# Dealing the early gate portions three to odd and one to even steps of two attentions

## The diff under test

The table `ends` tells how many portions are done after each step. Before, the shares of steps 0 to 16 are 1, 2, 2, 2, 1, 3, 2, 2, 1, 3, 2, 2, 1, 3, 2, 2, 1, and steps 17 to 32 have 2 each; a half ends (8, 16, ... 64 portions) at steps 4, 8, ... 32. After, even steps have 1 and odd steps 3, step 32 has none, and a half ends at steps 3, 7, ... 31. The four engines read the same table.

```diff
@@ attend
         e = early.take(portions)
 
-        ends, at = [], 0
+        ends = []
         for n in range(len(turns) + 1):
-            to = portions * (n + 1) // (len(turns) + 1)
-            at = min(to, (at // KT + 1) * KT)
-            ends.append(at)
+            ends.append(min(portions, 2 * n + 2 if n % 2 else 2 * n + 1))
 
         def upto(n):
```

## The program it belongs to

```python
def block_sweep_attention(q, k, v, scale, forget_cum):
    for start in range(0, s_len, Q_BLOCK):          # Q_BLOCK = 128
        end = start + Q_BLOCK
        logits = einsum('bqhd,bkhd->bhqk', q[:, start:end], k[:, :end]) * scale
        ...                                         # mask, and forget terms in one of the two
        p = softmax(logits)
        outs.append(einsum('bhqk,bkhd->bqhd', p, v[:, :end]))
...
merged = 0
for i in range(4):
    gate = sigmoid(h @ w_gate[i] + b_gate[i])       # four 1024x1024 products
    merged = merged + gate * (branches[i] @ w_branch_up[i])
```

## Baseline

| | |
|---|---|
| time, median of 3 | 3047.07 us |
| profiled execution | 3044.68 us |
| its span | 3042.9 us |
| PE (TensorE matmul) busy | 2795.7 us, 92% |
| DVE (VectorE) busy | 1432.6 us, 47% |
| ACT (ScalarE) busy | 950.9 us, 31% |
| probabilities' exponentials | first at 627.8 us, last at 1169.5 us, 64 in two attentions |
| granted TensorE clock, mean | 0.967 of full speed |

### One profiled run, no edit

One profiled execution on the slowest core, in us unless ns is written; L12 is line 12 of the kernel. 1 busy time (PEld: TensorE's weight loads), 2 busy tenths in 40 slices (PEclk: granted clock), 3 DMA queues, 4 the chain that ended last, 5 costly groups with the idle time before them and its releaser, 6 DMA issues. The chain is left out here.

```text
span 3042.9 us, 35042 instructions
## 1 busy us (share of the span) xinstructions
PE 2795.7 (92%) x14744; PEld 2164.3 (71%) x14744; DVE 1432.6 (47%) x1633; ACT 950.9 (31%) x1294; POOL 122.9 (4%) x187
## 2 busy tenths in 40 slices
PE   6999998899989899897999999999299989998988
PEld 5867776666757676685888888887177768877776
DVE  2165443343142246836434333233747779842943
ACT  3141122243222445513323233121346622223122
POOL 0001110000000200100000100000000000000000
PEclk9989999999999999999999999999699999999999
DMA  2121001111111103612233332111220121112231
GB/s 101 42 75 37 33 30 53 56 39 36 42 54 59 44 32 125 229 51 90 83 97 97 104 94 94 47 50 43 117 83 21 49 76 56 56 35 104 101 118 69
DMA packets 64213, 214.59 MB, mean 71 GB/s; under 512 B 7512, under 2 KB 12408, under 8 KB 63168
## 3 DMA queue, kind: packets, MB, share of 16 engines
q1 hardware_dynamic: 48608, 154.52, 15.5%
q0 software_dynamic: 15456, 57.94, 5.5%
HBM read 176.78 MB, written 35.65 MB: 70 GB/s over the span
## 5 line engine op out<-in xcount | busy, mean ns | idle before, releaser
L281 PE MATMUL psum<-mixer_in,weights_parts 128*128 128x512 f32 x2112 | 504.2, 399 | 19.2 <-PEq L185 16.2
L281 PEld LDWEIGHTS psum<-mixer_in,weights_parts 128*128 128x128 f32 x2112 | 398.1, 189 | 118.6 <-issue 17.7
L425 PE MATMUL psum<-hidden,weights_parts 128*128 128x512 f32 x1536 | 437.1, 426 | 32.0 <-ACT early_gate L449 14.6
L248 DVE TENSOR_TENSOR weights_parts<-weights_raw,weights_parts 128x1024 fp32r<-128x1024 f32 (+2 forms) x195 | 211.3, 1084 | 359.4 <-ACT weights_parts L232 359.4
L425 PEld LDWEIGHTS psum<-hidden,weights_parts 128*128 128x128 f32 x1536 | 288.6, 196 | 116.8 <-issue 33.0
L281 PE MATMUL psum<-mlp_in,weights_parts 128*128 128x512 f32 x1536 | 352.3, 391 | 1.5 <-PEq L2420 1.5
L281 PE MATMUL psum<-mlp_hidden,weights_parts 128*128 128x512 f32 x1536 | 352.2, 391 | 0.0
L281 PEld LDWEIGHTS psum<-mlp_in,weights_parts 128*128 128x128 f32 x1536 | 288.4, 188 | 65.3 <-issue 2.3
L281 PEld LDWEIGHTS psum<-mlp_hidden,weights_parts 128*128 128x128 f32 x1536 | 288.5, 188 | 63.1
L281 PE MATMUL psum<-hidden,weights_parts 128*128 128x512 f32 x1200 | 279.2, 395 | 8.8 <-PEq L619 3.4
L232 ACT CAST weights_parts<-weights_raw 128x1024 fp32r<-128x1024 f32 (+2 forms) x195 | 182.3, 935 | 335.1 <-PE psum L281 253.5
(11 more groups left out here) (447 smaller groups left out, 3145.5 us busy)
## 6 DMA issues: line engine op xcount, KB each, us to landing
weights_raw<-in_w_in SPq DMA_DIRECT2D x73, 512.0 KB, 3.6
weights_raw<-in_w_mlp SPq DMA_DIRECT2D x64, 512.0 KB, 3.6
mod_weights<-in_mod_w POOLq DMA_DIRECT2D x80, 256.0 KB, 3.6
weights_raw<-in_w_gate SPq DMA_DIRECT2D x32, 512.0 KB, 3.7
gate_scratch<-early_gate SPq DMA_DIRECT2D x64, 256.0 KB, 2.0
gate<-gate_scratch POOLq DMA_DIRECT2D x32, 512.0 KB, 3.8
weights_raw<-in_w_out SPq DMA_DIRECT2D x24, 512.0 KB, 3.7
x_tokens<-in_x SPq DMA_DIRECT2D x4, 1024.0 KB, 8.1
```

The costliest lines, as they stand in the source:

```text
L248: nc.vector.tensor_tensor(c.parts[:, s, 1, 0:w], c.raw[:, s, 0:w], c.parts[:, s, 0, 0:w].bitcast(F32), ALU.subtract).then_inc(c.low_ready, 1)
L281: mm = nc.tensor.matmul(c.psum[:, bank + h, 0:cols], c.parts[:, s, wp, at], moving(k, xp, h), start=(n < halves), stop=(n >= halves * (3 * ...
L425: mm = nc.tensor.matmul(c.psum[:, bank, :], c.parts[:, s, wp, at], self.hidden[:, k, xp, h * HALF:(h + 1) * HALF], start=(k == 0 and n == ...
```

## On the chip

Change in run time: +0.61%.

The kernel got slower. After the change 5 runs gave a median of 3066.43 us (3061.62 to 3077.74), beside 3047.07 us (3045.8 to 3052.08, 5 runs) before. The ratio is 1.0061, with a 95% interval of 1.0037 to 1.0084. The profiled execution took 3077.74 us, the longest of the five, with a span of 3076.0 us.

The account below looks back on a forecast made before the run. TensorE was taken to set the attentions' pace, with almost no slack against a chain over the other engines. Terms 4.2 - 2 + 0.6 + 5.3 + 0.8 = 8.9 us an attention, 18 us for both: 3063 us, range 3052 to 3072.

Parts of the forecast that it names:

- Even steps wait for the exponential, and the values do not help them: Steps 18 to 30: seven even steps lose a portion, about 0.6 us, and stand that much longer, +4.2 us an attention.
- the odd steps behind the spread: Odd steps just behind the spread lose their 0.39 us wait, in all about -2 us for each attention.
- Even steps below 16: Even steps with shorter chains than the later ones; losing a portion was still put at +0.6 us an attention.
- The copy and the cut of ScalarE where halves end: Halves ending at odd steps: 0.7 us each at steps 4 and 12, 1.3 at 8, 16 and 24; +5.3 us.
- the 1.3 us for step 24: At step 24 ScalarE's cut of the weights lies ahead of the exponential the short even step awaits: about 1.3 us.
- Step 32 without a portion: Last step of an attention has no portion to hide the last copies: +0.8 us.
- The other side: Even steps' exponentials come earlier than read, and three portions in odd steps cover every wait behind the spread: about 3044 us; faster 0.04.

## Afterwards

### Why the prediction was right

The forecast was 3063 us (3052 to 3072), slower, by 18 us; measured were 3066.43 us, 19.4 us over the kernel before. The sum came out right, in part by luck: two of its terms were too large, two costs were missing from it (VectorE's cut and, in one attention, a start at the lower clock), and these errors nearly cancelled. (A step's time below runs from the start of the transposes before it to that of its own.)

**The main cause.** The change moved the ends of the halves from even to odd steps, and thinned the even steps, whose chain over the other engines was, from step 18 on, already as long as TensorE's work. It cost the two attentions 18.9 us. The step times of the two traces give, changed minus before, for both attentions together:

| part | us |
|---|---|
| ScalarE's copy of a half and its cut at steps 4, 8, 12, 16 | 3.7 + 3.7 |
| VectorE's cut at steps 18 and 26 (changed kernel less the one with the cut a turn later) | 2.3 + 1.5 |
| thin even steps, the other growth from 17 to 30 | 2.6 + 2.5 |
| the rest of steps 1 to 15, step 31 and the end | 0.9 + 1.6 |

Together 18.8 us, against 18.9 us for the two attentions. The ends of the halves are 11.2 us of it, the thin even steps 5.1 us. Each was also run alone. Three and one portions with the ends left at even steps took 3055.36 us (ratio 1.0033, 1.0017 to 1.0049). Two portions everywhere with the ends at odd steps took 3056.75 us (1.0037, 1.0015 to 1.0059). The attentions grew by 7.7 and 9.5 us in these, 17.1 us together. These are not the two parts of the table: the first of these kernels has 2.8 of its 7.7 us at its start, outside the thin steps counted above, and the second has two portions where the changed kernel has one or three.

**Even steps wait for the exponential, and the values do not help them.** Right. The values come behind the transposes of an even step, so they fill the odd step after it. With one portion step 20 took 3.31 us, with two 3.32 us. The forecast had +4.2 us an attention for seven even steps and -2 us for the odd steps behind the spread: 2.2 us, and measured were 2.5 to 2.6 us. It put a portion at 0.6 us, and it is 0.68 us. The odd steps 17, 21, 25 and 29 of the second attention grew by 0.24, 0.19, 0.14 and 0.14 us where a portion is 0.68 us, so they hid 2.0 us of their 2.7 us.

**Even steps below 16.** Wrong: +0.6 us was expected for standing there. Steps 6, 10 and 14 became 0.66 to 0.68 us shorter, a full portion, so their chains were still shorter than the work.

**The copy and the cut of ScalarE where halves end.** Right in kind, too large in sum: 5.3 us an attention expected, 3.7 us measured at steps 4, 8, 12 and 16. Steps 4 and 12 cost 0.68 and 0.47 us (0.7 expected), steps 8 and 16 cost 1.29 and 1.28 us (1.3 expected). The failed step is the 1.3 us for step 24, which grew by 0.14 us in the first attention and not at all in the second. There VectorE's maximum of 896 columns is done so late that ScalarE's extra work almost fits beside it: in the first attention the maximum ended at 713.08 us and the exponential began at 713.23 us. In the second, ScalarE's cut there has only 256 columns and takes 0.42 us, and ScalarE still stood idle 0.41 us for the maximum. (The cut of 1024 columns took 1.06 us; the 0.94 us of the forecast is the mean of a group of mixed widths at another line, L232.) Step 16 is the other case: its ScalarE ran without a break from the copy at 1109.22 us to the exponential at 1111.12 us, and it took 3.49 us with one portion and with two.

**VectorE's cut.** Missing from the forecast. The low part of the weights is cut by VectorE (1.22 us at step 18) two turns after a unit's end. With the end at an odd step the cut falls just before the mask of an even turn. With it put back by one turn and nothing else changed, step 18 fell from 4.21 to 3.07 us and the kernel took 3060.64 us (ratio to before 1.0046, 1.0033 to 1.0059, against 1.0061, 1.0037 to 1.0084, with the cut where the change had it). These intervals overlap; in the traces' step times it is worth 3.7 us. Its 1.5 to 2.3 us an attention made up for the 1.6 us that ScalarE's work at the ends cost less than expected and the 0.6 us of the steps below 16; that the sum was so near is luck.

**Step 32 without a portion.** Right: +0.8 us expected. Two portions moved into earlier steps, 1.4 us, and the end became 0.5 us shorter, with a wait of 0.88 us before the last values. In the second attention the start cost another 0.8 us, which the forecast did not have. The three portions of step 1 took 4.19 us there, where two took 2.91 us before. They fell into a stretch in which TensorE ran at a granted clock of 0.50, the level of 1.2 GHz, after it had stood idle for 7.30 us. "TensorE: Matmul & The Clock Gate" of the Trainium skill, section "What's actually happening", names these same two levels, and idleness as the way to the lower one; the rows agree.

**The other side.** That three portions in the odd steps would cover every wait did not happen: the odd steps behind the spread did lose their wait, but that was 2.0 us an attention and already in the sum.

The new wait of a portion for the copy of the half before it (0.41, 0.39, 0.20 and 0.17 us) exists because all these halves share one PSUM bank. The Trainium skill says in "Perfetto Trace Analysis", section "Optimizing Tensor Performance", that independent groups of matmuls should rotate through different banks, so that the copying of one overlaps the next. These four waits, 1.2 us an attention, are what the trace shows of it; before the change the values stood between a half's end and the next portion, and the wait was not seen. A second bank was not tried.

### What to carry to other kernels

Filling belongs between the two ends of a chain over other engines, so a step's share is to be set by what its own transposes wait for, and not by how much work the step has behind them. Where filling ends a unit, it also triggers copies and cuts on the other engines; moving such an end by one step cost more here (11.2 us) than thinning the even steps (5.1 us), and in kernels with one of the two alone the attentions grew by 9.5 and 7.7 us. To judge such a move, follow each engine's program order from the trigger to the next link of the chain, VectorE's too.

### What the runs showed of the hardware that was not expected

Step times repeat from run to run to about 0.05 us once the clock is at its upper level: step 16 took 3.49 us in three kernels and step 23 of the second attention 5.95 to 5.96 us in the three kernels that deal three portions there. The runs as a whole spread much more: 3044.27 to 3071.04 us over 11 runs of one kernel. One such difference can be seen in the profile after. Its MLP matmuls took 397 ns in the mean, and 391 ns in the profile before, while the granted clock over 1600 to 2000 us was 1.00 in both. Over the whole MLP that is 14 us, and its cause stays open.
